# Moving the steps of a gated linear recurrence to other ticks of a static schedule

**Trace summary.** One profiled execution on the slowest core, in us unless ns is written; L12 is line 12 of the kernel. 1 busy time (PEld: TensorE's weight loads), 2 busy tenths in 40 slices (PEclk: granted clock), 3 DMA queues, 4 the chain that ended last, 5 costly groups with the idle time before them and its releaser, 6 DMA issues.

```text
span 1179.2 us, 15179 instructions; the slowest of 8 cores (1161.0 to 1179.2 us)
## 1 busy us (share of the span) xinstructions
PE 1030.5 (87%) x4984; PEld 640.8 (54%) x4984; DVE 778.9 (66%) x901; ACT 613.6 (52%) x674; POOL 170.2 (14%) x114
## 2 busy tenths in 40 slices
PE   2777888986799998889978995999999999999998
PEld 0324455663376675667645563666655555555554
DVE  0024236476486677857654766799988889887776
ACT  1232153545544123222245663889888888866664
POOL 0000000000000021200000000276644534200000
PEclk9986989998799899999898997999999999999999
DMA  9998896467836665745578999999999999999995
GB/s 289 333 333 306 260 320 205 137 218 221 271 137 225 246 242 196 259 177 207 200 226 307 309 341 342 333 340 340 333 336 342 334 333 341 340 329 338 339 329 199
DMA packets 47580, 330.57 MB, mean 280 GB/s; under 512 B 5656, under 2 KB 5912, under 8 KB 8976
## 3 DMA queue, kind: packets, MB, share of 16 engines
q1 hardware_dynamic: 42912, 312.64, 78.7%
q0 software_dynamic: 3440, 11.61, 3.1%
q10 hardware_dynamic: 1152, 5.36, 1.4%
HBM read 328.17 MB, written 1.41 MB: 279 GB/s over the span
## 4 chain that ended last, share of the span: by engine, by line
PE 43%; DMA 36%; DVE 9%; issue 6%; ACT 5%; SPq 0%; DVEq 0%; POOL 0%; ACTq 0%; PEldq 0%; POOLq 0%
PE ps L680 11%; DMA raw<-w_up_t 11%; PE ps L696 10%; DMA raw<-w_down_t 10%; DMA raw<-w_in_t 7%; PE ps L684 6%; DMA raw<-w_ada_t 6%; PE ps L695 5%; ACT w_hi L930 3%; PE ps L667 2%; DVE w_lo L1202 2%; DVE junk L1201 2%; DVE w_lo L1210 2%; PE ps L704 2%; DMA raw<-w_out_t 1%
## 5 line engine op out<-in xcount | busy, mean ns | idle before, releaser
L1210 DVE TENSOR_TENSOR w_lo<-raw,w_hi 128x2048 fp32r<-128x2048 f32 x200 | 456.9, 2291 | 186.8 <-ACT w_hi L930 123.5
L930 ACT ACTIVATE w_hi<-raw 128x2048 fp32r<-128x2048 f32 x200 | 383.2, 1916 | 245.5 <-DMA raw<-w_in_t 123.2
L680 PE MATMUL ps<-w_hi,hn 128*74 128x512 f32 x896 | 233.1, 403 | 14.2 <-DVE hn L1516 6.9
L680 PEld LDWEIGHTS ps<-w_hi,hn 128*74 128x74 f32 x896 | 128.1, 147 | 94.0 <-issue 26.0
L684 PE MATMUL ps<-w_lo,hn 128*74 128x512 f32 x448 | 123.1, 397 | 8.5 <-DVE w_lo L1210 8.2
L696 PE MATMUL ps<-hn,w_hi 128*128 128x512 f32 x512 | 130.2, 409 | 0.0
L1608 POOL COPY upb<-fvec 128x8 f32<-128x8 f32 x24 | 108.9, 4545 | 130.4 <-DVE uc L1530 117.5
L667 PE MATMUL ps<-raw,c_act 128*2 128x512 f32 x512 | 78.3, 696 | 46.7 <-DMA raw<-w_ada_t 33.1
L696 PEld LDWEIGHTS ps<-hn,w_hi 128*128 128x128 f32 x512 | 97.3, 194 | 38.2 <-issue 16.8
L680 PE MATMUL ps<-w_hi,gated 128*74 128x512 f32 x384 | 96.9, 394 | 0.3 <-ACT w_hi L930 0.3
L684 PEld LDWEIGHTS ps<-w_lo,hn 128*74 128x74 f32 x448 | 61.9, 144 | 56.9 <-issue 24.5
(11 more groups left out here) (226 smaller groups left out, 951.8 us busy)
## 6 DMA issues: line engine op xcount, KB each, us to landing
raw<-w_up_t SPq DMA_DIRECT2D x96, 1024.0 KB, 21.4
raw<-w_ada_t SPq DMA_DIRECT2D x64, 1024.0 KB, 15.6
raw<-w_down_t SPq DMA_DIRECT2D x48, 1024.0 KB, 22.6
raw<-w_in_t SPq DMA_DIRECT2D x40, 1024.0 KB, 9.8
raw<-w_ada_cols SPq DMA_DIRECT2D x32, 1024.0 KB, 9.6
raw<-w_out_t SPq DMA_DIRECT2D x16, 1024.0 KB, 19.4
x<-x_t ACTq DMA_DIRECT2D x4, 1040.0 KB, 30.5
c_all<-c_rows SPq DMA_DIRECT2D x1, 2048.0 KB, 23.6
```

Source lines behind the costliest of these rows:

```text
L680: pe.matmul(out, standing(kind, k, n), hi[:, j, :], start=begin and j == 0 and n == 0, stop=False)
L930: act.activation(high_of(u)[:], raw[SLOT[u]][:], ACT.Copy).then_inc(sem("hi_made"), 1)
L1210: dve.tensor_tensor(w_lo[SLOT[u]][:], raw[SLOT[u]][:], high_of(u)[:], ALU.subtract).then_inc(sem("lo_made"), 1)
```

**Timings so far.**

- median of 3 runs: 1184.91 us (1181.66 to 1185.0)
- profiled execution: 1180.76 us
- its span: 1179.2 us (cores 1161.0 to 1179.2)
- PE busy: 1030.5 us, 87%
- DVE busy: 778.9 us, 66%
- ACT busy: 613.6 us, 52%
- DMA: 330.57 MB, mean 280 GB/s
- chain that ended last, by engine: PE 43%, DMA 36%, DVE 9%, issue 6%, ACT 5%

**Computes.**

```python
def _rglru(xc, h0, w_a, b_a, w_x, b_x, lam, reset_first):
    r = sigmoid(einsum('btnc,ncd->btnd', xb, w_a) + b_a)     # first gate
    i = sigmoid(einsum('btnc,ncd->btnd', xb, w_x) + b_x)     # second gate
    log_a = -LRU_C * r * softplus(-lam)
    a = exp(log_a)
    mult = sqrt(-expm1(2.0 * log_a))
    b = mult * i * xf
    ...
    _, h = lax.associative_scan(combine, (a, b), axis=1)

xc, lru_conv_new = _causal_dwconv(xl, lru_conv_prev, w_lru_conv, b_lru_conv)   # width 4
hl, lru_h_new = _rglru(xc, ...)
```

**Change tried.** The ticks of the seven steps of each head, counted from the head's start, become others. The loop that places them is unchanged; `t` is 2 for the first head of a group of four and 6 more for each next one.

```diff
-LRU_TICKS = (0, 1, 3, 4, 6, 7, 8)
+LRU_TICKS = (-1, 0, 3, 5, 7, 8, 9)
```

**Estimate beforehand.** Between 186 and 372 us TensorE's waits were taken to set the pace, DMA moving only 137 to 271 GB/s. Gains of 8 us less costs of 4 us gave 4 us gained: 1181.0 us, range 1174 to 1189.

**Effect.** The kernel now needs 0.83% more time.

The kernel with the change took 1193.69 us (median of 20 runs, 1184.25 to 1204.39) beside 1184.95 us for the kernel before (20 runs): a ratio of 1.0083, 95% interval 1.0049 to 1.0116, so 6 to 14 us slower. The medians are of all executions, the ratios and intervals only of those in which no half of the chip was in its slower state, so a ratio need not be the quotient of the two medians. The forecast was 1181.0 us with a range of 1174 to 1189.

The account below looks back on a forecast made before the run.

Parts of the forecast that it names:

- The convolution one tick sooner gains 4 us: TensorE's gate products: an earlier convolution ends the 2.94 us wait and one of about 1 us, not the 1.96 us one.
- The second gate further from the first gains 2 us of short waits and 2 of the long one: Two short sigmoid waits go, 2 us; of the long one, 6.43 us, the query product running ahead wins 2 us.
- no instruction added: Whole kernel: no instruction is added or removed; only places in four queues move.
- The last head's gate and scan end later, 2 us: Last head: second gate slides behind another quarter projection, 2.02 us; coefficients, low weights, scan and page gather follow in series.
- A sigmoid waits for coefficients behind a column product, 2 us: A sigmoid now waits for coefficients queued behind a column product; an estimated cost of 2 us.
- The strongest other way: VectorE stands at next head's convolution while TensorE needs low weights; about 1.5 us in four heads, 1190 us; slower 0.24.

**Why the prediction was wrong.**

The kernel got 8.7 us slower by the medians (ratio 1.0083, 1.0049 to 1.0116), where 4 us of gain were forecast. TensorE goes through the projections xl1, q1, k0 and v0 in this order, each in units of weights that ScalarE rounds to a high part and VectorE completes with a low part; the stretch below runs from TensorE's first product of xl1 to its first of v0. The main cause is the second gate one tick later together with the coefficients one tick later: with these two put back and the convolution, root and scan left moved, the kernel took 1182.13 us beside 1181.98 before (ratio 1.0004, 0.9976 to 1.0031), and 10.6 of the 11.4 us by which the stretch had grown came back. Nearly all of the loss is waiting: on one core the stretch grew from 180.59 to 193.24 us, and TensorE's busy time in it from 158.44 to 159.47.

- *The convolution one tick sooner gains 4 us.* Right in kind and a little too large. Moved alone, it shortened the stretch by 3.3 us: of the two waits for it that were to end, the one of 2.9 us did and the one of 1 us did not. The time of the whole kernel does not show this gain (ratio 1.0018, 0.9945 to 1.0090).
- *The second gate further from the first gains 2 us of short waits and 2 of the long one.* This step failed. The waits of gate products for the first sigmoid went as forecast, from 9.1 to 1.5 us on one core. But the moved gate alone made the stretch 8.8 us longer, and the forecast had given it no cost outside the last head. A wait that goes is worth something only if the next one is shorter, and it was not: the gate's activations now stood on ScalarE ahead of the rounding of a weight, and in the changed kernel TensorE waited 7.9 us for high parts, 3.11 and 3.14 us at the longest; the next short product, which uses the same two PSUM banks, waited for the gate's sigmoid, 4.1 us in all; and at the end of k0 TensorE waited for the keys' copies. None of these waits stood in the kernel before for more than 0.3 us. The forecast looked at what waited for the gate, and not at what stood behind it in the queues of ScalarE and TensorE. It also had no instruction added: with the gate late, ScalarE made two more table loads of 1.28 us.
- *The last head's gate and scan end later, 2 us.* Right in kind, too small. The keys' copies on ScalarE stood behind the last scan, and TensorE waited 4.46 us for what they left; from k0's second unit to the first product of v0 the changed kernel lost 4.9 us, and 2.9 with the gate moved alone. The prediction followed the page gather, which had been on the chain before. After, the chain runs over the keys' copies, and the 2.9 us for which TensorE had waited for the gather behind v0's first product (core 2) are gone.
- *A sigmoid waits for coefficients behind a column product, 2 us.* The mechanism was there and was mis-sized: moving the coefficients back alone returned 4.0 us, and with the gate unmoved they cost 6.9 (188.8 against 181.9 us). VectorE stood 4.81 us for the next head's first tap, did the convolution, a low part and a column product, and made the coefficients at 247.39 us, though their input was done at 237.17. The Trainium skill, page "PSUM — Partial Sum Buffer", section "Engine vs sequencer instructions", says that the queues of ScalarE and VectorE are strictly first in, first out; the trace agrees: VectorE ran nothing in those 4.81 us, though TensorE was multiplying by the high part from 232.20 us on and the low part of the same weight was still to be made.
- *The strongest other way: VectorE stands at the next head's convolution while TensorE needs low weights, 1190 us.* This was in the trace, with waits of 4.6 us in all, the longest 3.31, where the kernel before had none. It was put down as the less likely case. It asks for both moves: with the convolution early and the gate and coefficients in their old places the low part was late by 0.64 us only, and with the convolution and the coefficients moved and the gate in its old place VectorE stood the same 4.81 us and TensorE waited for no low part of xl1. Its price was added up wrongly: four times 1.5 us on 1181.0 us make 1187, and about 1190 comes out only if the 4 us of gain are left out too.

The costs are not a sum. Alone, the gate costs 8.8 us, the late coefficients, root and scan 2.0, and the convolution gains 3.3, which makes 7.5 and not 11.4. The early convolution was a gain where the coefficients stayed ahead of it; with coefficients, root and scan late it made the stretch 5.7 us longer (188.8 beside 183.1). Nor is the gate's cost the sum over its heads: late in the first four it was 1.1 us, late in the last four 2.8, late in all 8.8.

**What to carry to other kernels.**

When a step moves in a static schedule, list what stands behind it in each engine's queue, not only what waited for it. A step that takes a tile or a bank with a single copy (here one lru_r, one lru_i and two shared PSUM banks) delays the same step of the next item, so an order such as "coefficients of this item, then convolution of the next" is worth keeping when steps are put off. Move one step at a time and read the stretch, since several moves at once can cost more than their sum, as here.

**What the runs showed of the hardware.**

- In every execution profiled but that of the kernel before, pairs of cores had a lower granted clock in this stretch, 0.78 to 0.87 where others had 0.91 to 0.95; the kernel before had none in its profile (0.92 to 0.94 on all eight). With the change, the four cores at 0.84 to 0.87 took 194.6 to 198.7 us for the stretch and the others 189.9 to 194.2. A single pair can be struck, without the rest of its half of the chip: from 213 to 290 us cores 4 and 5 of the changed kernel stood at 0.81 and 0.80 and cores 6 and 7 at 0.93 and 0.96. The change does not bring it: of 19 other executions of the kernel before on one chip, 18 had two to eight cores below 0.938 over the whole execution, where its profiled one had 0.946 to 0.954. What sets which cores it strikes was not found.
- The same sixteen wide products took 4.01 us in the kernel before and 4.69 to 5.52 with the gate moved alone, with the granted clock of that unit at 0.94 and 0.84. In the slower one TensorE had waited 2.38 us shortly before, and again 1.10 us in the middle. But these waits do not decide it: another core of the same execution had both, and its products took 3.97 and 3.96 us at 0.97. Over the whole stretch the busy time of the slower one did not grow (158.25 us beside 158.44), so the clock was paid back elsewhere.
